# Hybrid retention / RG-LRU / PEER block: score banks, weight splitting on ScalarE and VectorE, order of the sines, of the rows and of the last chunk

## The edit

Score tiles of a head go to four PSUM banks instead of two in turn. The exponential and the two sines of ScalarE move behind the copies of the first and of the second v/g group. The weights of q, k and of the mix are split by ScalarE (high) and VectorE (low) instead of GpSimd, and the low part overwrites the raw weights in place, so their slot is reloaded only after TensorE has used it. The 16 zero fills are issued from SyncE's queue, among the weight loads. Of the last head the mask comes ahead of the group norm of the head before. Three of the first four lows of the queries move from the stage after the first LayerNorm into the mix. Tile 0's rows begin earlier and go on at a slightly lower rate, and one group of the choice is moved. In the last output chunk TensorE does all of token tile 2, then all of tile 3.

```diff
     if x < 10:
         return 0
     if x < Q_HALVES:
-        return min(2 * K, 3 * (x - 9) // 2)
-    return min(FIRST_ROWS, 2 * K + 8 * (x - Q_HALVES + 1) // 9)
+        return min(QUERY_ROWS, 1 + 5 * (x - 10) // 3)
+    return min(FIRST_ROWS, QUERY_ROWS + 7 * (x - Q_HALVES + 1) // 8)
 
 
 def pieces_by(x):
 
-    first = 0 if x < 7 else min(8, 4 * (x - 6))
+    first = 0 if x < 8 else min(8, 4 * (x - 7))
...
+QUERY_ROWS = 2 * K + 4
...
-    if _n in (1, 5, 9, 12, 16, 19):
+    if _n in (1, 5, 8, 12, 16, 19):
...
+        def score_part(i, p):
+
+            return (bank(4)[:, 0:SEQ], bank(5)[:, 0:SEQ - P], bank(p)[:, 0:SEQ - 2 * P], bank(2 + p)[:, 0:P])[i]
...
-            with sp.Fori(1, U_PQ // NW + 1) as r:
+            with sp.Fori(1, U_QK // NW + 1) as r:
                 for s in range(NW):
                     sp.wait_ge(halves_split, 2 * (NW * r + s + 1 - NW))
+                    sp.dma_start(wslot[s], w_units[NW * r + s]).then_inc(w_landed[s], 16)
+            sp.wait_ge(zeros_set, 1)
+            with sp.Fori(U_QK // NW + 1, U_PQ // NW + 1) as r:
+                for s in range(NW):
+                    if s % 2:
+                        sp.dma_start(gate_z[bass.ds(2 * r - 2 * (U_QK // NW + 1) + s // 2, 1)].rearrange(
+                            "a p m t -> p (a m) t"), zeros.rearrange("p (a t) -> p a t", a=1).broadcast_to(
+                            [P, 8, 2 * P])).then_inc(zero_done, 16)
+                    sp.wait_ge(halves_done, 2 * (NW * r + s + 1 - NW))
                     sp.dma_start(wslot[s], w_units[NW * r + s]).then_inc(w_landed[s], 16)
 
             def load_v(u):
@@ -469,16 +487,15 @@
...
-            act.wait_ge(lam_ready, 1)
-            act.activation(lam[2], lam[1], ACT.Exp, scale=-1.0).then_inc(lam_ready, 1)
-
-            act.wait_ge(trig_ready, 1)
-            act.activation(sinT, sinT, ACT.Sin).then_inc(sin_done, 1)
-            act.activation(cosT, cosT, ACT.Sin).then_inc(sin_done, 1)
-
             for g in range(4):
                 if g == 1:
                     act.dma_start(decay, decay_c).then_inc(decay_landed, 16)
+                    act.wait_ge(lam_ready, 1)
+                    act.activation(lam[2], lam[1], ACT.Exp, scale=-1.0).then_inc(lam_ready, 1)
+                if g == 2:
+                    act.wait_ge(trig_ready, 1)
+                    act.activation(sinT, sinT, ACT.Sin).then_inc(sin_done, 1)
+                    act.activation(cosT, cosT, ACT.Sin).then_inc(sin_done, 1)
...
+            def mix_high_half(i, j=0):
+
+                slot = j % 8
+                act.wait_ge(halves_done, H_SPLIT + (i + j - 3 if not isinstance(i, int) or i + j >= 4 else
+                                                    -1 if i + j == 0 else 0))
+                half = slot % 2
+                if half == 0:
+                    act.wait_ge(w_landed[slot // 2], 2 * (i + j - slot) + 16 * (U_QK // NW + 1))
+                used = HALF // 2 if half and isinstance(i, int) and i + j >= H_STREAM - H_SPLIT else HALF
+                act.activation(hi4[:, slot % 4, 0:used], wslot[slot // 2][:, half * HALF:half * HALF + used], ACT.Copy
+                               ).then_inc(hi_done, 1)
+
+            for i in range(4):
+                mix_high_half(0, i)
             lru(HEADS - 1, 1, False)
-
-            act.wait_ge(zeros_set, 1)
-            for n in range(16):
-                act.dma_start(gate_z[n], zeros.rearrange("p (a t) -> p a t", a=1).broadcast_to([P, 8, 2 * P])
-                              ).then_inc(zero_done, 16)
-            with act.Fori(0, HEADS - 1) as h:
+            for i in range(4, 8):
+                mix_high_half(0, i)
+
+
+            def norm_sd(h):
                 act.wait_ge(var_ready, h + 1)
                 act.activation(sd, sd, ACT.Sqrt).then_inc(sd_ready, 1)
+
+            with act.Fori(0, HEADS // 2 - 1) as r:
+                for p in range(2):
+                    for j in range(4):
+                        mix_high_half(8 * r + 8, 4 * p + j)
+                    norm_sd(2 * r + p)
+            for j in range(4):
+                mix_high_half(MIX, j)
+            norm_sd(HEADS - 2)
...
+            def mix_low(i, j=0, used=HALF):
+
+                slot = j % 8
+                half = slot % 2
+                cols = slice(half * HALF, half * HALF + used)
+                dve.wait_ge(hi_done, i + j + 1)
+                dve.tensor_tensor(lo4[:, slot // 2, half, 0:used], wslot[slot // 2][:, cols],
+                                  hi4[:, slot % 4, 0:used].bitcast(F32), ALU.subtract).then_inc(lows_done, 1)
+
+            for i in range(4):
+                mix_low(0, i)
...
+            def mask(h, p):
                 for i in range(TT):
                     n = SEQ - P * i
                     dve.wait_ge(scores_mm, TT * h + i + 1)
-                    dve.tensor_tensor(probs[:, i, 0:n], bank(4 + i % 2)[:, 0:n],
+                    dve.tensor_tensor(probs[:, i, 0:n], score_part(i, p),
                                       decay[:, bass.ds(h, 1), 0:n].rearrange("p a t -> p (a t)"),
                                       ALU.mult).then_inc(masked, 1)
...
+            def next_head(r, p, last=False):
+                h = 2 * r + p
+                mask(h - 1, 1 - p)
+                rotate_q(h, p)
+                mix_low(8 * r + (0 if p == 0 else 8), 4 if p == 0 else 0)
+                mix_low(8 * r + (0 if p == 0 else 8), 5 if p == 0 else 1)
+                rotate_k(h, p)
+                if last:
+                    mask(h, p)
+                mix_low(8 * r + (0 if p == 0 else 8), 6 if p == 0 else 2)
+                mix_low(8 * r + (0 if p == 0 else 8), 7 if p == 0 else 3)
+                group_norm(h - 1, 1 - p)
+
+            with dve.Fori(1, HEADS // 2 - 1) as r:
                 for p in range(2):
-                    h = 2 * r + p
-                    mask(h - 1)
-                    rotate_q(h, p)
-                    rotate_k(h, p)
-                    group_norm(h - 1, 1 - p)
-            mask(HEADS - 1)
+                    next_head(r, p)
+            next_head(HEADS // 2 - 1, 0)
+            next_head(HEADS // 2 - 1, 1, True)
...
             def add_mix(c):
+                for j in range(3):
+                    mix_low(MIX + 8 * c + 8, j, HALF // 2 if c == 3 and j % 2 else HALF)
                 for t in range(TT):
                     dve.wait_ge(mix_bank_done, TT * c + t + 1)
-                    cols = h_tok[:, t, bass.ds(c * COLS, COLS)]
+                    cols = h_tok[:, t, c * COLS:(c + 1) * COLS]
                     dve.scalar_tensor_tensor(out=cols, in0=cols, scalar=ALPHA, in1=bank(t), op0=ALU.mult,
                                              op1=ALU.add).then_inc(mix_added, 1)
+                if c < 3:
+                    mix_low(MIX + 8 * c + 8, 3)
...
-                if k % 5 == 0:
-                    stream_low(k // 5)
+                if k == 15:
+                    stream_low(3)
...
-                if x == 9:
+                if x == 7:
...
-            dve.wait_ge(halves_done, H_END)
             for t in range(2, TT):
+                if t == 2:
+                    dve.wait_ge(tile2_done, 1)
+                else:
+                    dve.wait_ge(halves_done, H_END)
                 acc = h_tok[:, t, :]
...
             def scores(h, p, first=False):
                 pe.wait_ge(rot_q, h + 1)
                 pe.wait_ge(rot_k, h + 1)
+                if not first:
+                    pe.wait_ge(masked, TT * h)
                 for i in range(TT):
-                    if not (first and i < 2):
-                        pe.wait_ge(masked, TT * h + i - 1)
-                    pe.matmul(bank(4 + i % 2)[:, 0:SEQ - P * i], kT[p][:, P * i:P * i + P],
+                    pe.matmul(score_part(i, p), kT[p][:, P * i:P * i + P],
...
+                for tiles in ((0,), (1,)) if last else ((0, 1),):
+                    for m in range(4):
...
+                            if 1 in tiles:
+                                mm.then_inc(halves_done, 1)
+                    if tiles == (0,):
+                        mm.then_inc(tile2_done, 1)
```

More of the change, by code:

```diff
@@ L41 @@
 H_STREAM = 2 * U_PQ
+H_SPLIT = 2 * U_QK
 Q_HALVES = 2 * KT
+MIX = 2 * (U_OUT - U_QK)
 H_PEER = 2 * U_PEER
@@ L358, in build @@
         y_ready = sem("y_ready")
+        tile2_done = sem("tile2_done")
         y_stored = sem("y_stored")
@@ L530, in _ @@
                 act.activation(src_high[:, h, :], bank(4 + h % 3), ACT.Copy).then_inc(mix_high, 1)
+                if h % 2:
+                    mix_high_half(MIX, 4 + h // 2)
             for c in range(4):
@@ L556, in stream_high @@
                     high(x, x % 8, 16 * (U_PQ // NW + x // 8 + 1))
-            for x in range(4):
-                stream_high(x)
+            for i in range(MIX + 8, H_STREAM - H_SPLIT + 4):
+                mix_high_half(i - i % 8, i % 8)
             act.wait_ge(var_ready, HEADS + 1)
@@ L612, in small_work @@
                 for g in range(HEADS):
```

(97 more changed lines are left out.)

25 lines of the change are left out of this document (13 added, 12 removed).

## The program it belongs to

```python
proj = h @ w_in                                   # (512, 2048) @ (2048, 6144)
q, k, v, g, xr, gr = jnp.split(proj, ...)
y_ret = retention(q, k, v, g, positions)          # 8 heads x 128: rotary, decayed scores, GroupNorm, silu gate
y_lru = rglru(xr, gr, ...)                        # conv 4, two gates, linear recurrence, gelu gate
mix = jnp.concatenate([y_ret, y_lru], -1) @ w_out
h = layer_norm(DN_ALPHA * h + mix, ln1_g, ln1_b)
h = layer_norm(DN_ALPHA * h + peer(h, w_pq, sub_keys, peer_u, peer_v), ln2_g, ln2_b)

def peer(x, ...):                                 # 8 heads, 128 x 128 product keys, top 16 of 16384 experts
    q = x @ w_pq
    s1, s2 = q1 @ sub_keys[:, 0].T, q2 @ sub_keys[:, 1].T
    expert, gates = top16(s1 (+) s2), softmax
    act = gelu(einsum('thkd,td->thk', peer_u[expert], x))
    return einsum('thk,thkd->td', gates * act, peer_v[expert])
```

## Where the time went without the edit

| | before |
|---|---|
| median of 3 runs | 2971.08 us (2967.38 to 2973.77) |
| the profiled execution | 2967.88 us, its span 2966.1 us |
| PE busy | 2861.4 us (96%) |
| DVE busy | 2116.3 us (71%) |
| POOL busy | 1762.0 us (59%) |
| ACT busy | 713.0 us (24%) |
| chain that ended last, by engine | PE 53%, POOL 19%, issue 14%, DVE 6%, ACTq 2% |
| chain, POOL's scatters into gate_d (L728) | 12% of the span |
| chain, ScalarE's queue issuing the 16 zero fills (L517) | 2% of the span |

### One profiled run, no edit

The page is one execution under the profiler, slowest core; times in us unless marked ns, Lnnn a source line. Parts: engine busy times, 40 slices in busy tenths (PEclk is TensorE's granted clock), DMA queues, the critical chain, the costliest instruction groups (busy, mean ns, idle before and its releaser), DMA issues.

```text
span 2966.1 us, 34909 instructions
## 1 busy us (share of the span) xinstructions
PE 2861.4 (96%) x12704; PEld 2303.8 (78%) x12704; DVE 2116.3 (71%) x3009; ACT 713.0 (24%) x1016; POOL 1762.0 (59%) x1029
## 2 busy tenths in 40 slices
PE   7999999999899999999999999999999999999996
PEld 6888777878767788888788888888876676777764
DVE  6005764431268888888788888888849999889787
ACT  1003320010022232222222223232232323232321
POOL 5666654546404366888888888888626454345520
PEclk9999999999999999999999999999999999999998
DMA  5222264242229999999999999999989999999994
GB/s 222 85 99 91 100 233 142 84 148 107 85 83 385 361 348 318 358 343 350 327 335 336 351 339 350 353 355 349 368 335 372 413 415 414 415 413 410 412 414 203
DMA packets 199732, 861.70 MB, mean 291 GB/s; under 512 B 56784, under 2 KB 86608, under 8 KB 106704
## 3 DMA queue, kind: packets, MB, share of 16 engines
q0 software_dynamic: 96256, 402.90, 36.8%
q1 hardware_dynamic: 64368, 400.58, 35.4%
q10 hardware_dynamic: 39008, 57.03, 5.3%
HBM read 809.97 MB, written 50.46 MB: 290 GB/s over the span
## 4 chain that ended last, share of the span: by engine, by line
PE 53%; POOL 19%; issue 14%; DVE 6%; DMA 3%; DVEq 2%; ACTq 2%; ACT 1%; SPq 0%; POOLq 0%
POOL gate_d L728 12%; PE psum L1605 6%; PE psum L1607 5%; PE psum L1608 5%; PE psum L1609 5%; PE psum L1378 3%; PE psum L1380 3%; PE psum L1379 3%; PE psum L1358 3%; PE psum L1359 3%; PE psum L1360 3%; POOL ring L708 3%; POOL rows L708 2%; PE psum L1514 2%; ACTq L517 2%
## 5 line engine op out<-in xcount | busy, mean ns | idle before, releaser
L728 POOL DMA_INDIRECT gate_d<-work x256 | 563.1, 2200 | 79.6 <-issue 77.7
L1570 PE MATMUL psum<-src_high,hi 128*128 128x384 f32 x1536 | 526.5, 343 | 19.6 <-DVE lo L1021 19.1
L1571 PE MATMUL psum<-src_low,hi 128*128 128x384 f32 x1536 | 515.4, 336 | 0.0
L1572 PE MATMUL psum<-src_high,lo 128*128 128x384 f32 x1536 | 515.2, 335 | 0.0
L551 ACT ACTIVATE hi<-ring 128x1024 fp32r<-128x1024 f32 x230 | 230.1, 1025 | 832.9 <-PE psum L1572 507.8
L1563 PE MATMUL psum<-big,ring 128*128 128x384 f32 x1024 | 335.4, 486 | 0.0
L693 POOL TENSOR_SCALAR w_high<-ring 128x1024 fp32r<-128x1024 f32 x128 | 138.0, 1078 | 323.4 <-PE psum L1360 169.2
L708 POOL DMA_INDIRECT ring<-peer_v,work x128 | 178.2, 1392 | 253.2 <-DVE vg L1177 169.1
L695 POOL TENSOR_TENSOR w_low<-ring,w_high 128x1024 fp32r<-128x1024 f32 x128 | 315.3, 2463 | 18.8 <-issue 0.2
L1570 PEld LDWEIGHTS psum<-src_high,hi 128*128 128x128 f32 x1536 | 289.7, 189 | 30.3 <-DVE lo L1021 21.0
L1021 DVE TENSOR_TENSOR lo<-ring,hi 128x1024 fp32r<-128x1024 f32 x230 | 272.9, 1189 | 56.1 <-ACT hi L551 42.3
(11 more groups left out here) (273 smaller groups left out, 5495.8 us busy)
## 6 DMA issues: line engine op xcount, KB each, us to landing
ring<-u_units SPq DMA_DIRECT2D x128, 1024.0 KB, 7.2
ring<-peer_v SPq DMA_DIRECT2D x86, 1024.0 KB, 13.7
ring<-w_units SPq DMA_DIRECT2D x79, 1024.0 KB, 4.8
work<-peer_v SPq DMA_DIRECT2D x21, 1024.0 KB, 13.6
big<-peer_v SPq DMA_DIRECT2D x21, 1024.0 KB, 13.5
gate_d<-big ACTq DMA_DIRECT2D x16, 1024.0 KB, 14.0
products<-mid ACTq DMA_DIRECT2D x32, 512.0 KB, 9.3
big<-gate_d SPq DMA_DIRECT2D x24, 512.0 KB, 11.7
```

The costliest lines, as they stand in the source:

```text
L728: pool.indirect_dma_start(gate_d, bass.IndirectOffsetOnAxis(st_s[side][:, j:j + 1], 0), val_s[side][:, j:j + 1], None, compute_op=ALU.add) ...
L1570: pe.matmul(dst, wh, src_high[:, kt, P:SEQ], start=(kt == 0), stop=False)
L1571: pe.matmul(dst, wh, src_low[:, kt, P:SEQ], start=False, stop=False)
L1572: mm = pe.matmul(dst, wl, src_high[:, kt, P:SEQ], start=False, stop=False)
```

## Measured

New time over old: 0.9838, so faster.

The changed kernel took 2920.82 us (median of 4 runs, 2918.6 to 2929.88) against 2969.23 us for the kernel before, measured beside it: 48 us less, ratio 0.9838 with a 95% interval of 0.9816 to 0.9860. The prediction of 2942 us with 2926 to 2957 us forecast the right direction and too small a gain. Measured again later, the same kernel took 2926.09 us against 2965.95 us (ratio 0.9865, 0.9837 to 0.9892), 40 us less.

What follows compares the result with a forecast made beforehand. The prediction took TensorE to bound the kernel. Its terms, 7 + 7 + 3 + 3 + 7 + 4 = 31 us, of which 29 were kept, gave 2942 us, between 2926 and 2957 us.

Steps and rivals of the forecast that it cites:

- the passage from the RG-LRU to q and k: Between the RG-LRU and q and k: 12 us gained, 5 us lost, 7 us net.
- earlier rows: In the dense chunks, rows that begin sooner take perhaps 4 us of TensorE's 19.1 us wait for lows.
- the zero fills: From 420 to 480 us, fills on ScalarE's queue hold up the first group norm: 12 us to gain.
- the first low that TensorE now waits for: Entering q and k, TensorE waits until VectorE ends a recurrence and makes a 1.19 us low: 5 us lost.
- Four banks: Four score banks make the six heads between lose about 0.6 us less each: 3 us.
- Moving the split: Moving the weight split off GpSimd gains nothing by itself.
- The three lows taken off the path behind the first LayerNorm: After the first LayerNorm, two lows of 1.19 us and one of half that leave VectorE's path: 3 us.
- The prediction's way to a slower kernel: Half of 64 new VectorE lows delay TensorE in full: 38 us, ending near 2980 us; slower given 0.04.
- Moving the sines behind the second group's copies: From 60 to 120 us, ScalarE no longer holds copies behind its sines: 31 matmuls, 7 us gained.
- The last head: At the last head, no gain: its group norm still stands before the first mix tile.
- The last chunk done tile by tile: At the end, VectorE's 6.82 us idle before tile 2 goes and tile 3 follows without a gap: 7 us.
- The 2 us withheld for new small waits: Over the whole kernel, 29 us kept of the 31 us summed, to allow for new small waits.

## Afterwards

### Why the prediction was wrong

The change makes the kernel 40 to 48 us faster (2926.09 against 2965.95 us, and 2920.82 against 2969.23 us when it was first measured). The traces place 39.5 us of it: TensorE reaches the dense products with peer_u 31.2 us sooner (1024.3 instead of 1055.5 us), and 8.3 us are gained behind them. The main causes are gaps of TensorE that the program order of ScalarE and VectorE made and that the change removes: 11.4 us between the RG-LRU and the heads of q and k, 8.4 us at ScalarE's sines, 6.8 us at the end, 6.0 us at the first exponential of the top-16 choice. The parts ahead of the dense products repeat within 0.3 us in two profiles of the changed kernel; of the kernel before there is one profile.

The prediction summed 31 us, kept 29 of them and forecast 2942 us. Its direction and its kind of cause were right. Three steps failed: it put the wait for the first exponential at nothing (6.0 us), it sized the passage from the RG-LRU to q and k at 7 us net (11.4 us), and it credited earlier rows with 4 us in the dense stretch, which no run shows.

These steps alone don't carry the time out of the range. The 39.5 us taken off the 2969.23 us before give 2929.7 us, inside it. The other 9 us of the first measurement lie in the dense stretch, by an estimate: outside it the changed kernel's two profiled executions agree within 0.2 us (1794.5 and 1794.7 us), which leaves about 1124 us for it in the median of 2920.82 us and, with the 1833.9 us of the kernel before, about 1134 us in that of 2969.23 us. In the later measurement the same working gives 1130 us for both kernels, and the time, 2926.09 us, was just inside the range. So on which side of the bound the time fell was in part chance, and whether any of the 9 us belongs to the change stays open.

**The exponential of the first choice was left out: 6 us.** In the kernel before, ScalarE's program has the first exponential four slots of the weight stream behind the piece of the choice that feeds it, among its copies of weights. VectorE's timeline before (start, us, line, operation, idle before and its releaser):

```profile
871.19 0.17 DVE L1131 SCALAR_TENSOR_TENSOR topk<-topk 128x16 f32<-128x16 f32 x1
882.88 0.16 DVE L1142 RECIPROCAL topk<-topk 128x1 f32<-128x1 f32 x1 [11.51 <-ACT topk L587]
...
883.54 0.69 DVE L1021 TENSOR_TENSOR lo<-ring,hi 128x512 fp32r<-128x512 f32 x1
```

VectorE stands still for 11.51 us until ScalarE has made the exponential (L587), the low that TensorE needs (L1021; a low is the remainder part of a half unit of weights) stands behind it at 883.54 us, and TensorE waits 4.32 us. Then its matmuls start slowly (the chain: start, us, what):

```profile
884.29 0.80 PE psum L1519
885.08 0.43 PE psum L1520
...
887.58 0.24 PE psum L1520
```

Seven matmuls start 0.36 to 0.80 us apart, before the pace is back at 0.23 us. The granted clock is 0.50 from 884.4 to 887.2 us, the lower level of 1.2 GHz, and 1.00 from 887.6 us on; before it TensorE had stood idle for the 4.32 us. So the stall cost 4.3 us of waiting and about 1.7 us of slow matmuls. After the change the same steps follow each other without a wait:

```profile
845.50 0.18 DVE L1209 SCALAR_TENSOR_TENSOR topk<-topk 128x16 f32<-128x16 f32 x1
...
846.04 0.16 DVE L1223 RECIPROCAL topk<-topk 128x1 f32<-128x1 f32 x1
```

With the schedule of tile 0's rows and of the choice put back alone, a wait of 11.53 us of VectorE and one of 4.32 us of TensorE came back, and the dense products began 6.1 us later. The place of the exponential was put back together with the rest of that schedule, not by itself; that it is the cause is read from what VectorE waited for. The prediction had seen this part of the change only as rows that begin sooner.

**Rows that begin sooner were credited with 4 us in the dense chunks, and none is seen.** TensorE's wait for lows there was 19.1 us before and 19.1 us after. The stretch of the unsplit dense products took 1132.2 us before and 1133.6 and 1127.6 us in two profiles after; with the row schedule put back it took 1123.6 us. Over all seven profiled executions it lies between 1123.6 and 1139.6 us: 1123.6, 1132.2 and 1139.6 us with the old row schedule, 1127.6 to 1137.5 us with the new one. A gain of 4 us would be smaller than this scatter, so it is not shown to be absent.

**The passage from the RG-LRU to q and k: 11.4 us instead of 7 us.** The passage is the time from the gate products of RG-LRU block 6 to the output products of the second head. The prediction took 12 us for the zero fills, from the number of matmuls in a window of 60 us, and 5 us of loss for the first low that TensorE now waits for. Both were mis-sized, and the four banks' part was missing. The zero fills cost time in the way that the prediction said: on ScalarE's queue their issue takes 52.65 us, and the square root of the first group norm (L521) stands behind them:

```profile
403.98 0.63 ACT L504 ACTIVATE work<-work 128x512 f32<-128x512 f32 x1 [3.44 <-DVE work L891]
403.98 52.65 ACTq L517 DMA_DIRECT2D gate_d<-big  x16
456.83 0.20 ACT L521 ACTIVATE small<-small 128x4 f32<-128x4 f32 x1 [52.22 <-issue]
```

VectorE waits 11.14 us for that root and does the next mask (L935) after the norm, and TensorE, whose later score tiles of the second head need the banks that this mask frees, waits 6.04 us for it:

```profile
457.07 0.18 DVE L950 RECIPROCAL small<-small 128x4 f32<-128x4 f32 x1 [11.14 <-ACT small L521]
459.84 1.16 DVE L935 TENSOR_TENSOR work<-psum,rows 128x512 f32<-128x512 f32 x2 [0.39 <-issue]
```

```profile
452.88 1.67 PE L1443 MATMUL psum<-work 128*128 128x512 f32 x4
460.59 1.65 PE L1443 MATMUL psum<-work 128*128 128x256 f32 x4 [6.04 <-DVE work L935]
```

With the fills moved alone, the passage took 91.6 us instead of 98.9 us, so they are worth 7.4 us, not 12. The window held other stalls too, so its matmul count wasn't the price of one cause. With all of the change but the split of weights, which stayed on GpSimd, the passage took 85.4 us: another 6.1 us, and of the edits added only the four banks act inside the passage. With the whole change it took 87.5 us, so moving the split costs 2.0 us there, not 5. 7.4 + 6.1 - 2.0 us are the 11.4 us, up to rounding. The parts are not independent: with two banks put back in the changed kernel the passage took 90.6 us, so there the four banks are worth 3.1 us. Without them the first head's third score tile waits for a mask that stands behind a rotation. Of the 2.0 us one wait of TensorE for the first low is seen:

```profile
382.09 0.50 PE L1448 MATMUL psum<-src_high,hi 128*128 128x512 f32 x1 [1.78 <-DVE lo L960]
```

**Four banks: 3 us between the heads, as forecast, and 5.1 us in all.** The heads are 26.19 us apart instead of 26.76 us, which over five periods is 2.8 us. The number came right by luck: the prediction took 0.6 us for each of six heads, which would be 3.6 us, from 0.50 us of idle time in a stretch of 60 us, which holds more than two heads, and that idle time gives 0.2 us for each. The banks' part at the first head was not in the term. With two banks put back in the changed kernel the queries began 5.1 us later; the kernel's time, 39 us below the kernel before beside it, didn't show that.

**Moving the split gives nothing by itself, as forecast.** With all of the change but the split, the kernel took 2927.30 us, 43 us below the kernel before, and its first dense product started 1.1 us sooner than in the changed kernel (1023.2 against 1024.3 us). The three lows taken off the path behind the first LayerNorm go with 2.9 us gained there, as forecast, but the other lows in VectorE's program cost 2.0 us at the passage and 1.7 us between the heads' end and the first freed bank of the mix. The prediction's way to a slower kernel, half of the 64 new lows delaying TensorE by 38 us, did not come true: the only wait of TensorE for one of them that is over 0.5 us is that of 1.78 us. They also act through what stands behind them: where the mix begins, TensorE waits for the remainder of its other operand (src_low) 4.3 us with the split moved, 2.0 us with the split on GpSimd (in total, times, longest):

```profile
PE psum L1475 <- DVE src_low L1049: 4.3, 1, 4.3
```

```profile
PE psum L1401 <- DVE src_low L994: 2.0, 1, 2.0
```

**The rest was sized about right.** Moving the sines behind the second group's copies goes with 8.4 us (7 forecast). TensorE's waits for ScalarE's copies of v and g, before and after (in total, times, longest):

```profile
PE psum L1378 <- ACT vg L484: 8.9, 3, 7.4
```

```profile
PE psum L1475 <- ACT vg L501: 2.0, 3, 0.8
```

That is 6.9 us of waiting. The other 1.5 us are slow matmuls, as at the exponential: behind the wait of 7.42 us, from 65.22 to 68.29 us before, seven matmuls start 0.34 to 0.60 us apart instead of 0.23 us, and the granted clock of the window from 60 us was 0.94, now 1.00. No run moved the sines alone. The last head gave nothing (-0.5 us): the waits of 3.6 and 2.1 us at its scores shrank to 0.8 us, and the wait of 4.3 us for src_low came in their place. The last chunk done tile by tile removed the 6.8 us of VectorE's idle, also not tried alone. From the last dense product to tile 2 took 752.9 us before and 744.6 us after: 6.8 us of idle and 1.5 us more that no run explains. With the fills moved alone, where the end of the program is as before, it took 754.9 us with 8.8 us of idle, so the gain at the end can vary by 2 us between executions. The 2 us withheld for new small waits were not needed.

By terms: 31 us summed, + 6.0 for the exponential, - 4.0 for the rows, + 4.4 at the passage, + 1.4 for the sines, + 1.5 unexplained and - 0.8 in small ones (heads, last head, lows, tail, mix) give 39.5 us.

### What to carry to other kernels

Price a stall from the wait itself plus the slow matmuls behind it (here 4.3 us of waiting and 1.7 us at the lower clock), or from one period between two like milestones. The number of instructions in a window mixes several causes. Ask of each moved line in a diff which wait stands behind it: here the schedule around a 16-wide exponential was worth 6 us, and the work moved between engines was worth nothing. Two edits that shorten the same passage need not add up: the four banks were worth 6.1 or 3.1 us there, with the split on GpSimd or moved. Before crediting a term of 4 us, look at how much its stretch varies between executions of one kernel, here 6 us.

### What the runs showed of the hardware that was not expected

VectorE's instructions with two inputs in SBUF take longer in this trace while GpSimd splits weights. The last steps of RG-LRU block 6 on VectorE and GpSimd's instructions at the same time, before:

```profile
384.59 1.27 DVE L891 SCALAR_TENSOR_TENSOR work<-work 128x512 f32<-128x512 f32 x1
...
387.32 1.94 DVE L896 TENSOR_TENSOR_SCAN work<-work 128x512 f32<-128x512 f32 x1
389.51 2.48 DVE L900 TENSOR_TENSOR ring<-work 128x512 f32 x1 [0.25 <-issue]
```

```profile
382.92 2.39 POOL L695 TENSOR_TENSOR w_low<-ring,w_high 128x1024 fp32r<-128x1024 f32 x1
387.15 1.04 POOL L693 TENSOR_SCALAR w_high<-ring 128x1024 fp32r<-128x1024 f32 x1 [1.84 <-PE psum L1360]
388.34 3.11 POOL L695 TENSOR_TENSOR w_low<-ring,w_high 128x1024 fp32r<-128x1024 f32 x1
```

The same three on VectorE after, with GpSimd idle:

```profile
376.23 0.69 DVE L932 SCALAR_TENSOR_TENSOR work<-work 128x512 f32<-128x512 f32 x1
...
378.39 1.23 DVE L937 TENSOR_TENSOR_SCAN work<-work 128x512 f32<-128x512 f32 x1
379.87 0.69 DVE L941 TENSOR_TENSOR ring<-work 128x512 f32 x1 [0.25 <-issue]
```

The product took 2.48 us against 0.69 us, the recurrence 1.94 against 1.23 us, the fused product 1.27 against 0.69 us; the instruction of 2.48 us ends 0.54 us behind the end of GpSimd's 3.11 us one (391.99 against 391.45 us), and it began 1.17 us after it. Undisturbed, the three are 3.1 us shorter together. The Trainium skill, SBUF — State Buffer, section "SBUF: two separate sides", says that VectorE and GpSimd share one pair of ports under an exclusive lock and not by a split of the bandwidth, and that a VectorE operation with two SBUF inputs contends for it with a GpSimd operation that reads SBUF. This trace agrees: the three have both inputs in SBUF, and each ends 0.5 to 1.1 us behind the end of the GpSimd instruction that was running when it began, a little less than its undisturbed duration. Yet with the split left on GpSimd the kernel was as fast (43 us below the kernel before, against 40 and 48 us with the split moved), and the passage in which these instructions lie was 2.0 us shorter.

The 16 zero fills took 52.65 us to issue in a row from ScalarE's queue, 3.3 us each on average. Spread among the weight loads on SyncE's queue each takes 0.57 to 0.69 us (start, us, line, operation; after):

```profile
393.98 0.69 SPq L403 DMA_DIRECT2D gate_d<-big  x1
...
415.73 0.57 SPq L403 DMA_DIRECT2D gate_d<-big  x1
```

These two are 22 us apart, and all 16 lie between 394 and 771 us. No run tells whether the queue or the spacing makes the difference. The Trainium skill, DMA: Bandwidth & Descriptors, section "Rules for kernel authors", says that spreading DMAs over the issuing engines gives no bandwidth and only saves the sequencers' time to issue. The runs agree as far as they go: moving the fills to SyncE alone shortened the passage by 7.4 us, through what stood behind them on ScalarE.
